# Attention block: moving the value products in front of the logits within each TensorE step

## Chip, cores and metric

The kernel runs on one core of a Trainium2 chip. The metric is the device time of one execution in microseconds (us). Three executions of the kernel before gave 1446.03, 1448.91 and 1452.91 us, with a median of 1448.91 us.

## What is computed

One decoder layer on a sequence of 1024 tokens of width 1024: adaLN modulation and RMSNorm, one input projection, two groups of attention heads, an output projection, a SwiGLU network and a last norm. The change lies in the two attention groups, which are, cut to what matters:

```python
def _stick_breaking_attention(q, k, v):            # 8 heads of 64
    z = einsum('bthd,bshd->bhts', q_block, k) * scale        # logits, 128 queries a block
    log_1m_beta = where(causal, log_sigmoid(-z), 0.0)
    tail = cumsum(log_1m_beta, axis=3, reverse=True) - log_1m_beta
    A = where(causal, exp(log_sigmoid(z) + tail), 0.0)
    out = einsum('bhts,bshd->bthd', A, v)

def _dsa_attention(...):                           # 8 heads of 64, one shared key and value
    # keys chosen per query (top 256 of an indexer's scores); here as a mask added to the logits
    logits = einsum('bthd,btkd->bhtk', q_block, k_sel) * scale - slopes * dist
    p = softmax(logits); out = p @ v_sel
```

## The kernel before

The program has two blocks with a barrier between them. The first holds the modulation, the projections and both attention groups (the function `attention`, line 993 on), the second the output projection and the channel mixer. Within a block each engine has its own instruction list, in an order written out by hand, and the lists are tied together by semaphores.

Attention goes by **rows**. Row r is one head and one block of 128 queries; there are 16 heads of 8 rows, 128 rows in all (`NR`). A head starts with its longest row (1024 keys) and ends with its shortest (128 keys), so row 8k has 1024 columns, row 8k+1 has 896, and so on. Rows 0 to 63 (`SBR` is 64) are stick breaking, rows 64 to 127 softmax.

For a stick-breaking row the work goes round the engines like this:

- TensorE writes the logits into one of three slots of PSUM, `ps_z` (`logits`, lines 1397 to 1402). They wait for the scan of the row three before, which had the slot.
- ScalarE makes two sigmoids of them, `beta` (line 1196) and 1 - beta in place (line 1198). Both stand in `betas(r)`.
- VectorE scans 1 - beta into `stick_left` (line 1306).
- GpSimd multiplies the two into `a_rows` (line 1279). There are two buffers of four rows, a **group** each, so a group waits until the group two before is transposed.

A softmax row has the matmuls of lines 1394 and 1395, one reduction on VectorE (line 1321) and one exponential on ScalarE (line 1211).

Four rows make a group, and group `gr` is worked off in **units** (gr, b), one for each block b of 128 keys: eight units for the upper four rows of a head, four for the lower four. A unit is four transposes or fewer (line 1437) into half a bank of PSUM, a copy to `aT` in SBUF by ScalarE (line 1229) or VectorE (line 1331), and one product with the values (line 1453) that adds up in `ps_o`. After a group's last product VectorE empties `ps_o` into `o_full` (line 1343, in softmax line 1346), and the first product of the next group waits for that (`od`).

`attention_plan` deals out units to steps, beginning five rows behind (`LEAD`). Steps 8k+5 to 8k+8 take two units each (an upper group), steps 8k+9 to 8k+12 one each. It also gives each unit a place: the bank `ps_at` (kind "t"), or the right half of a `ps_z` slot whose row is short. In steps 8k the three slots hold long rows, so both units go to `ps_at`, one after the other, and the second waits for the copy of the first, which ScalarE makes.

TensorE's step r is, in order: the transposes of the step's units, the logits of row r+2, the products of step r-1's units, and in softmax the spread of the row sums (line 1460). In steps 3, 19, 35 and 51 the transposes of a pair of value heads (line 1425) stand in front.

The lists of the other engines matter too. ScalarE's step r is, from line 1202 on:

```python
            if r + 1 < SBR:
                betas(r + 1)
            ...
            for n in of_step[r]:
                if not by_act(n):
                    continue
                act.wait_ge(td, n + 1)
                ...
                act.activation(aT[:, n % NA, s], place(("u", n))[:, s], ACT.Copy).then_inc(cpa, 1)
```

So the sigmoids of the next row stand ahead of the copies of this step's units. VectorE's step r is the scan (or softmax reduction) of row r, in the first three heads' last four rows also a piece of the key selection, then its copies, then `o_full` of a group that ended in step r-1. GpSimd's step is the product of row r, then pieces of the modulation (lines 1265, 1269), then low halves and sums of squares of finished outputs (lines 1289, 1295).

Of the kernel before, what the change touches and what calls it, by code (L numbers as in the profile page):

```python
# [947 lines left out]
def upper(gr):  # L948

    return 1 - gr % 2  # L950
# [42 lines left out]
def attention(nc, k, g, A, scr, p1, base):  # L993

    NZ, LEAD, VSTEP = 3, 5, 3
# [3 lines left out]
    def values_at(r):  # L999

        return r < SBR and r % (2 * NT) == VSTEP
# [6 lines left out]
    NR, STEPS = len(rows), len(of_step)  # L1008
# [64 lines left out]
    def place(e):  # L1073
        kind, x = bank[e]
        return z[:, x, HALF:SEQ] if kind == "z" else tr[:]
# [6 lines left out]
    def copied(n):  # L1082

        return cpa if by_act(n) else cpd, sum(by_act(m) == by_act(n) for m in range(n + 1))

    def left(n):
        gr, b = units[n]
        return P * max(0, b - 4 * upper(gr))
# [4 lines left out]
    def spread(r):  # L1093
        return [gr for gr in end if gr >= SBG and end[gr] == r]
# [265 lines left out]
    def tensor(pe):  # L1360
        def await_freed(e):
            if e is None:
                return
            kind, n = e
            if kind == "v":
                pe.wait_ge(v_rdy, n + 1)
            elif kind == "s":
                pe.wait_ge(sc, n - SBG + 1)
            else:
                pe.wait_ge(*copied(n))  # L1370

        def logits(r):
            h, i = rows[r]
            w, j, y, stage = P * (i + 1), h % 2, r - SBR, r // SBR
            if r == NZ - 1:
                pe.wait_ge(p1.full, p1.NALL)
            if i == NT - 1:
                if stage:
                    pe.wait_ge(d_loaded[j], 32 * ((h - NH) // 2 + 1))
                    if y == 0:  # L1380
                        pe.wait_ge(p1.kdup, 16)
                else:
                    pe.wait_ge(loaded[j], 96 * (h // 2 + 1))
            if r >= NZ:
                if r - NZ < SBR:
                    pe.wait_ge(scd, r - NZ + 1)
                else:
                    pe.wait_ge(tt, y - NZ + 1)
            await_freed(row_follows.get(r))
            block = slice(P * i, P * i + P)  # L1390
            for c in range(0, w, HALF):
                x = slice(c, min(c + HALF, w))
                if stage:
                    pe.matmul(z[:, r % NZ, x], qs[j][:, block], g.kdh[:, x], start=True, stop=False)
                    last = pe.matmul(z[:, r % NZ, x], qs[j][:, block], g.kdl[:, x], start=False, stop=True)
                else:
                    pe.matmul(z[:, r % NZ, x], qh[j][:, block], ks[j][:, x], start=True, stop=False)
                    pe.matmul(z[:, r % NZ, x], ql[j][:, block], ks[j][:, x], start=False, stop=True)
            if stage:
                last.then_inc(zr, 1)  # L1400
            else:
                pe.matmul(z[:, r % NZ, block], g.tneg[:], g.bigid[:], start=False, stop=True,
                          skip_group_check=True).then_inc(z_rdy, 1)

        pe.wait_ge(p1.kdh, 2)
        for r in range(NZ - 1):
            logits(r)

        def await_place(r, e):
            await_freed(follows[e])  # L1410
            if r + NZ - 1 < NR and bank[e] == ("z", (r + NZ - 1) % NZ) and r >= 1:
                if r - 1 < SBR:
                    pe.wait_ge(scd, r)
                else:
                    pe.wait_ge(tt, r - SBR)

        for r in range(STEPS):
            if values_at(r):
                y = r // (2 * NT)
                pe.wait_ge(v_loaded, 32 * (y + 1))  # L1420
                for x in range(2):
                    await_place(r, ("v", 2 * y + x))
                    for b in range(4):
                        for part in vt:
                            last = pe.matmul(place(("v", 2 * y + x))[:, P * b:P * b + P],
                                             part[:, P * (4 * x + b):P * (4 * x + b) + P], g.identr[:],
                                             start=(part is vt[0]), stop=(part is vt[1]))
                    last.then_inc(v_tr, 1)
            for n in of_step[r]:
                gr, b = units[n]  # L1430
                await_place(r, ("u", n))
                if gr < SBG:
                    pe.wait_ge(mul, 4 * gr + 4)
                else:
                    pe.wait_ge(ex, 4 * (gr - SBG) + 4)
                for q in range(left(n) // P, 4):
                    last = pe.transpose(place(("u", n))[:, P * q:P * q + P], a[gr % 2][:, q, P * b:P * b + P], g.ident[:])
                last.then_inc(td, 1)
            if r + NZ - 1 < NR:
                logits(r + NZ - 1)  # L1440
            for n in of_step[r - 1] if r >= 1 else ():
                gr, b = units[n]
                s = slice(left(n), HALF)
                pe.wait_ge(*copied(n))
                if b == 0:
                    if gr < SBG:
                        pe.wait_ge(v_rdy, 2 * (gr // 4) + 2)
                    elif gr == SBG:
                        pe.wait_ge(p1.vdc, 2)
                    if gr >= 1:  # L1450
                        pe.wait_ge(od, gr)
                v = vs[:, gr // 4 % 2, b] if gr < SBG else g.vd[:, b]
                pe.matmul(o[:, s], v, aT[:, n % NA, s], start=(b == 0), stop=(b == 4 * upper(gr) + 3),
                          skip_group_check=True).then_inc(vd, 1)
            for gr in spread(r):
                d = gr - SBG
                await_freed(follows["s", gr])
                pe.wait_ge(rc, d + 1)
                for b in range(4):
                    last = pe.matmul(place(("s", gr))[:, P * b:P * b + P],  # L1460
                                     rs[:, 4 * d + b:4 * d + b + 1].to_broadcast([P, P]), g.ident[:],
                                     start=True, stop=True)
                last.then_inc(sd, 1)

    p = Programs(sync, scalar, gpsimd, tensor, vector)
    p.load_head = load_head
    return p
# [1333 lines left out]
```

## Time and profile before

| what | value |
|---|---|
| median of three executions | 1448.91 us (1446.03 to 1452.91) |
| profiled execution, its own time | 1448.33 us |
| its span, first to last instruction | 1446.6 us |
| granted TensorE clock, mean over the span | 0.975 |
| TensorE matmul busy | 1341.9 us, 93% |
| VectorE, ScalarE, GpSimd busy | 1021.0, 683.7, 722.7 us |
| stick-breaking rows | about 320 to 490 us of the span |
| softmax rows | about 490 to 663 us |

The profiled execution took 1448.33 us, of which 1.7 us lie outside the span. Times in the rows are us from the start of the span. A busy share of TensorE is not its utilisation, since matmuls are pipelined and their ends are modelled; the distance between two starts tells more.

### The profile page before, as it was taken

Reading aid. Unit: us, or ns where it says so; the run is one execution under the profiler, and the core shown is the slowest. Engines: PE = TensorE matmul, PEld = TensorE weight load, DVE = VectorE, ACT = ScalarE, POOL = GpSimd, SP = SyncE. Lnnn points to the kernel's source line nnn. Section 1 sums busy time; section 2 is a strip of 40 time slices with the busy share of each in tenths; the row PEclk is TensorE's granted clock in tenths of the full one; section 3 lists DMA queues with packets and bytes.
Section 4 is the critical chain, followed back from the end, with each engine's and each line's share of the span. In section 5 each row is a group of like instructions: output and inputs, shape, how many; then the busy total and the mean of one; then the engine's idle time right before and its main releaser. Section 6 shows DMA issues by size and latency. Waiting matters only on the chain.

```text
span 1446.6 us, 18529 instructions
## 1 busy us (share of the span) xinstructions
PE 1341.9 (93%) x6181; PEld 1071.7 (74%) x6181; DVE 1021.0 (71%) x1464; ACT 683.7 (47%) x1153; POOL 722.7 (50%) x624
## 2 busy tenths in 40 slices
PE   2899999998899999997998899999999999999997
PEld 2668888776566666665876778888888888887886
DVE  4778699988867655553675986666666666368787
ACT  5456677736676655554115633222323234354332
POOL 3134454556677866550002165555555556578552
PEclk9899899998999999998999999999999999999999
DMA  9521244456533344315453244444444445989432
GB/s 326 177 63 30 88 131 130 145 175 189 131 91 100 106 114 118 86 37 197 157 170 117 87 143 163 167 168 167 168 153 145 149 144 197 356 295 327 156 110 117
DMA packets 123562, 220.20 MB, mean 152 GB/s; under 512 B 9386, under 2 KB 52500, under 8 KB 123220
## 3 DMA queue, kind: packets, MB, share of 16 engines
q1 hardware_dynamic: 123476, 219.12, 45.9%
q8 instruction: 46, 0.75, 0.2%
q14 instruction: 40, 0.33, 0.1%
HBM read 160.90 MB, written 57.93 MB: 151 GB/s over the span
## 4 chain that ended last, share of the span: by engine, by line
PE 42%; DVE 7%; issue 2%; DMA 1%; ACT 1%; POOL 0%; DVEq 0%; POOLq 0%; SPq 0%; ACTq 0%
PE ps_out L2288 26%; PE ps_out L2314 12%; PE ps_out L1641 1%; PE ps_out L1625 1%; DVE mod_acc_final L1708 1%; DMA scr_mod_final<-mod_acc_final 1%; DVE y_full L1729 1%; ACT square_junk L2206 0%; DVE x L2550 0%; DVE y_gated L1741 0%; DVE down_part L2548 0%; DVE wgu_lo L2395 0%; PE ps_out L1649 0%; DVE wo_lo_sb L1692 0%; DVE h_sum_t L2362 0%
## 5 line engine op out<-in xcount | busy, mean ns | idle before, releaser
L1985 POOL TENSOR_TENSOR wgu_lo<-wgu_raw,wgu_hi 128x512 fp32r<-128x512 f32 x66 | 97.2, 1481 | 127.6 <-ACT wgu_hi L1977 127.6
L2222 POOL TENSOR_TENSOR dn_lo<-dn_raw,dn_hi 128x512 fp32r<-128x512 f32 x77 | 126.6, 1662 | 67.4 <-ACT dn_hi L2128 67.4
L1977 ACT ACTIVATE wgu_hi<-wgu_sum 128x512 fp32r<-128x512 f32 x88 | 55.2, 632 | 200.0 <-DVE wgu_sum L2378 80.0
L2288 PE MATMUL ps_out<-h_b_t_hi,wgu_hi 128*128 128x512 f32 x352 | 138.3, 393 | 6.7 <-DVE h_b_t_lo L2366 2.6
L2288 PE MATMUL ps_out<-h_b_t_lo,wgu_hi 128*128 128x512 f32 x352 | 137.6, 391 | 0.0
L2288 PE MATMUL ps_out<-h_b_t_hi,wgu_lo 128*128 128x512 f32 x352 | 137.6, 391 | 0.0
L483 POOL TENSOR_TENSOR win_lo<-win_raw,win_hi 128x256 fp32r<-128x256 f32 (+1 forms) x84 | 66.4, 821 | 139.0 <-ACT win_hi L473 115.5
L2128 ACT ACTIVATE dn_hi<-dn_raw 128x1024 fp32r<-128x1024 f32 x77 | 81.2, 1062 | 114.4 <-PE ps_out L2314 55.7
L2314 PE MATMUL ps_out<-dn_hi 128*128 128x512 f32 x308 | 120.4, 391 | 0.0
L2314 PE MATMUL ps_out<-dn_hi,dn_lo 128*128 128x512 f32 x308 | 119.9, 389 | 0.0
L2314 PE MATMUL ps_out<-dn_lo,dn_hi 128*128 128x512 f32 x308 | 119.9, 389 | 0.0
L2446 DVE TENSOR_TENSOR dn_lo<-dn_raw,dn_hi 128x512 fp32r<-128x512 f32 x77 | 84.1, 1124 | 45.1 <-ACT dn_hi L2128 45.0
L1279 POOL TENSOR_TENSOR a_rows<-beta,stick_left 128x1024 f32<-128x1024 f32 (+3 forms) x64 | 83.6, 1314 | 49.3 <-DVE stick_left L1306 28.7
L839 DVE TENSOR_SCALAR_CACHE_REDUCE cmp_junk<-score,thr 128x768 uint8<-128x768 f32 (+3 forms) x96 | 103.7, 1131 | 1.3 <-DVE thr L863 0.2
L1985 POOL TENSOR_TENSOR wgu_lo<-wgu_sum,wgu_hi 128x512 fp32r<-128x512 f32 x40 | 60.0, 1502 | 77.5 <-ACT wgu_hi L1977 77.5
L1306 DVE TENSOR_TENSOR_SCAN stick_left<-ps_z,scan_zero 128x1024 f32<-128x1024 f32 (+3 forms) x64 | 85.5, 1344 | 11.1 <-ACT ps_z L1198 7.1
L107 PE MATMUL ps_proj<-hTh,win_hi 128*128 128x512 f32 (+1 forms) x288 | 90.2, 395 | 2.4 <-ACT proj_full L593 1.6
L107 PE MATMUL ps_proj<-hTl,win_hi 128*128 128x512 f32 (+1 forms) x288 | 89.8, 393 | 0.0
L107 PE MATMUL ps_proj<-hTh,win_lo 128*128 128x512 f32 (+1 forms) x288 | 89.5, 392 | 0.0
L631 ACT ACTIVATE cmp_junk<-score,thr 128x384 int8<-128x384 f32 (+2 forms) x93 | 66.0, 711 | 36.1 <-DVE thr L863 36.0
L2288 PEld LDWEIGHTS ps_out<-h_b_t_hi,wgu_hi 128*128 128x128 f32 x352 | 66.5, 189 | 21.5 <-issue 5.2
L2288 PEld LDWEIGHTS ps_out<-h_b_t_lo,wgu_hi 128*128 128x128 f32 x352 | 66.6, 189 | 13.7
(346 smaller groups left out, 3650.9 us busy)
## 6 DMA issues: line engine op xcount, KB each, us to landing
scr_act_sums<-act_sums SPq DMA_DIRECT2D x11, 1792.0 KB, 6.9
dn_raw<-scr_act_sums SPq DMA_DIRECT2D x77, 256.0 KB, 5.3
wmod_c<-in_w_mod_dram SPq DMA_DIRECT2D x48, 256.0 KB, 2.9
wgu_raw<-in_w_gate_dram SPq DMA_DIRECT2D x11, 1024.0 KB, 5.5
wgu_raw<-in_w_up_dram SPq DMA_DIRECT2D x11, 1024.0 KB, 5.4
wd_sums<-in_w_down_dram SPq DMA_DIRECT2D x11, 1024.0 KB, 4.8
scr_wd_sums<-wd_sums SPq DMA_DIRECT2D x11, 1024.0 KB, 4.1
dn_raw<-scr_wd_sums SPq DMA_DIRECT2D x44, 256.0 KB, 7.0
```

Source lines behind the costliest of these rows:

```text
L107: last = pe.matmul(ps[:, s], w[:, t, :], x[:, t, s], start=(t == 0 and w is wh and x is xh), stop=(t == KD - 1 and w is wl))
L483: last = pool.tensor_tensor(low[:, t:t + 2, 0:w], raw[:, n % 2, t:t + 2, 0:w], high[:, t:t + 2, 0:w].bitcast(F32), ALU.subtract)
L631: last = act.activation(junk[:, w].bitcast(mybir.dt.int8), g.score[:, w], ACT.Sign, scale=-1.0, bias=thr[:, c:c + 1].bitcast(F32), accum_o ...
L839: last = dve.tensor_scalar(junk[:, w], g.score[:, w], at(i - 2), None, op, ALU.add, accum_out=cnt[:, i - 2:i - 1])
L1279: pool.tensor_tensor(a[gr % 2][:, rows[r][1] % 4, 0:w], bt[:, r % NB, 0:w], pb[:, r % NPB, SEQ - w + 1:SEQ + 1], ALU.mult).then_inc(mul, 1)
L1306: dve.tensor_tensor_scan(pb[:, r % NPB, SEQ - w:SEQ][:, ::-1], z[:, r % NZ, 0:w][:, ::-1], zero[:].to_broadcast([P, w]), 1.0, ALU.mult, AL ...
L1985: pool.tensor_tensor(sl[slot(m, x)][:], src, sh[slot(m, x)][:].bitcast(F32), ALU.subtract).then_inc(wlp, 1)
L2128: act.activation(bh[q % NSLOT][:], braw[entry(q)][:], ACT.Copy).then_inc(dhi, 1)
L2222: pool.tensor_tensor(bl[q % NSLOT][:, 1], braw[entry(q)][:, 1], bh[q % NSLOT][:, 1].bitcast(F32), ALU.subtract).then_inc(dlw, 1)
L2288: last = pe.matmul(bank(m, b), a[s][:, t], h[x][t // 2][:, t % 2], start=(fresh and t == 0 and a is sh and h is hh), stop=(t == 3 and a is ...
L2314: last = pe.matmul(ps[:, y], a[s][:, 0, P * b:P * b + P], w[s][:, 1], start=(fresh and q % NPR == 0 and a is bh and w is bh), stop=(q % NP ...
L2446: dve.tensor_tensor(bl[q % NSLOT][:, 0], braw[entry(q)][:, 0], bh[q % NSLOT][:, 0].bitcast(F32), ALU.subtract).then_inc(dla, 1)
```

## The change

In every step of TensorE the products of the last step's units are issued ahead of the logits of row r+2 instead of behind them. Nothing is added or removed, and no other engine's list changes.

```diff
                 for q in range(left(n) // P, 4):
                     last = pe.transpose(place(("u", n))[:, P * q:P * q + P], a[gr % 2][:, q, P * b:P * b + P], g.ident[:])
                 last.then_inc(td, 1)
-            if r + NZ - 1 < NR:
-                logits(r + NZ - 1)
             for n in of_step[r - 1] if r >= 1 else ():
                 gr, b = units[n]
                 s = slice(left(n), HALF)
@@ -1452,6 +1450,8 @@
                 v = vs[:, gr // 4 % 2, b] if gr < SBG else g.vd[:, b]
                 pe.matmul(o[:, s], v, aT[:, n % NA, s], start=(b == 0), stop=(b == 4 * upper(gr) + 3),
                           skip_group_check=True).then_inc(vd, 1)
+            if r + NZ - 1 < NR:
+                logits(r + NZ - 1)
             for gr in spread(r):
                 d = gr - SBG
                 await_freed(follows["s", gr])
```

## Rows read from the trace of the kernel before

**Rows 1.** Busy time by stretch: us, PE, PEld, DVE, ACT, POOL, clock, DMA share, GB/s.
```profile
341.00:360.00 19.00, 17.37 (x87) 11.76 (x85) 16.38 (x17) 12.69 (x21) 12.27 (x9) 0.99 0.56 152
490.00:663.00 173.00, 160.70 (x843) 113.82 (x841) 89.21 (x217) 92.70 (x215) 103.53 (x91) 1.00 0.31 90
```

**Rows 2.** Waits, 341 to 490 us: total us, times, longest.
```profile
ACT beta L1196 <- PE ps_z L1402: 15.2, 22, 3.1
DVE o_full L1343 <- PE ps_o L1453: 14.0, 7, 2.0
...
PEld ps_at L1437 <- ACT aT L1229: 5.7, 7, 1.4
```

**Rows 3.** TensorE in order of time, steps 31 and 32.
```profile
412.62 1.93 PE L1453 MATMUL ps_o<-aT,sb_v 128*128 128x512 f32 x4
414.39 0.38 PE L1437 MATMUL ps_at<-ident,a_rows 128*128 128x128 f32 x2
415.25 0.33 PE L1437 MATMUL ps_at<-ident,a_rows 128*128 128x128 f32 x1 [0.47 <-ACT aT L1229]
```

**Rows 4.** ScalarE in order of time, same stretch: row 33, then step 32's copy.
```profile
412.82 0.92 ACT L1196 ACTIVATE beta<-ps_z 128x896 f32<-128x896 f32 x1 [0.61 <-PE ps_z L1402]
413.77 0.90 ACT L1198 ACTIVATE ps_z<-ps_z 128x896 f32<-128x896 f32 x1
414.81 0.38 ACT L1229 ACTIVATE aT<-ps_at 128x256 f32<-128x256 f32 x1
```

**Rows 5.** ScalarE and TensorE in order of time, step 48.
```profile
454.02 0.93 ACT L1196 ACTIVATE beta<-ps_z 128x896 f32<-128x896 f32 x1
```
```profile
454.69 0.38 PE L1437 MATMUL ps_at<-ident,a_rows 128*128 128x128 f32 x2
456.22 0.33 PE L1437 MATMUL ps_at<-ident,a_rows 128*128 128x128 f32 x1 [1.15 <-ACT aT L1229]
```

**Rows 6.** TensorE in order of time, steps 33 to 35.
```profile
417.74 0.60 PE L1437 MATMUL ps_at<-ident,a_rows 128*128 128x128 f32 x4
418.09 0.48 PE L1397 MATMUL ps_z<-sb_k_stack,sb_q_hi 128*128 128x512 f32 x1
...
418.92 0.87 PE L1453 MATMUL ps_o<-aT,sb_v 128*128 128x256 f32 x4
...
422.45 0.30 PE L1425 MATMUL ps_z<-ident_rounded,sb_vT_hi 128*128 128x128 f32 x1 [0.69 <-DVE stick_left L1306]
```

**Rows 7.** VectorE in order of time, the same steps.
```profile
419.83 0.69 DVE L1343 COPY o_full<-ps_o 64x512 f32<-64x512 f32 x1 [1.99 <-PE ps_o L1453]
420.55 1.76 DVE L1306 TENSOR_TENSOR_SCAN stick_left<-ps_z,scan_zero 128x768 f32<-128x768 f32 x1
```

**Rows 8.** TensorE in order of time, step 29.
```profile
405.86 0.63 PE L1437 MATMUL ps_at<-ident,a_rows 128*128 128x128 f32 x4 [0.99 <-POOL a_rows L1279]
```

**Rows 9.** VectorE and TensorE in order of time, step 38.
```profile
428.30 0.69 DVE L1343 COPY o_full<-ps_o 64x512 f32<-64x512 f32 x1
```
```profile
428.74 0.48 PE L1397 MATMUL ps_z<-sb_k_stack,sb_q_hi 128*128 128x512 f32 x1
```

**Rows 10.** VectorE and TensorE in order of time, steps 73 and 74 (softmax).
```profile
520.22 0.68 DVE L1346 TENSOR_TENSOR o_full<-ps_o,rsum_spread 64x512 f32<-64x512 f32 x1 [0.57 <-PE ps_o L1453]
```
```profile
520.59 0.40 PE L1395 MATMUL ps_z<-kdl,d_q_stack 128*128 128x512 f32 x1
521.05 1.10 PE L1453 MATMUL ps_o<-aT,vd 128*128 128x512 f32 x2
```

**Rows 11.** TensorE in order of time, first matmul of the second block.
```profile
668.97 0.80 PE L1625 MATMUL ps_out<-wo_hi,o_sbT_hi 128*128 128x512 f32 x1 [6.61 <-ACT wo_hi L1565]
```

**Rows 12.** An idle stretch of TensorE, and the granted clock in two stretches.
```profile
387.38 0.66 PE L1437 MATMUL ps_z<-ident,a_rows 128*128 128x128 f32 x4 [2.75 <-DVE aT L1331]
```
```profile
322.00:341.00 19.00, 11.85 (x51) 10.73 (x50) 12.18 (x12) 13.25 (x20) 11.64 (x13) 0.65 0.82 235
384.00:388.00 4.00, 1.25 (x11) 1.01 (x10) 3.97 (x4) 0.24 (x1) 3.92 (x4) 1.00 0.78 183
```

## The prediction, written before the changed kernel was run

> **What bounds the kernel now.** I read the page first for the shares, then the busy time by stretch, then the waits within the stick-breaking rows, and last every engine in order of time over single heads. By stretch [rows 1] TensorE is busy 160.70 of 173 us in softmax, with VectorE at 89.21, and 17.37 of 19 us early in the stick-breaking rows. There VectorE comes near it with 16.38, since in the first three heads it also makes the key selection. So attention is bound by TensorE, and an edit to its order is worth what it adds to or takes from the moments at which it stands still. The next block starts behind a barrier, and its first matmul comes 6.61 us after TensorE's last one [rows 11]: a microsecond won or lost by the end of attention goes to the end whole.
>
> The waits [rows 2] show where the engines meet. The 22 waits of ScalarE for logits matter most: in much of this stage its sigmoids run right behind TensorE. VectorE waits for the last product of a group seven times, 14.0 us in all, and TensorE waits for ScalarE's copy seven times. Both are once a head, and the change moves both.
>
> **What is moved.** The same matmuls run at the same cost, so the sum of their work is unchanged. The seams between kinds of matmul are new, and I cost them at nothing: the logits of step 33 start 0.35 us after its four transposes' first one [rows 6], so this seam leaves no gap, and no row shows one that does. A hidden cost would be a part of such a distance in each step; I keep 2 us of either sign for it. No DMA and no queue is touched. What changes is when others get their input: products come earlier by the length of one row's logits, logits later by the length of one step's products.
>
> **Logits later: the stall in steps 8k.** Take step 32. In step 31 the logits of row 33 are followed by the products at 412.62, and step 32's transposes start at 414.39 [rows 3]. ScalarE starts row 33's sigmoids at 412.82, that is 0.20 us after whatever TensorE issued behind the logits, having waited 0.61 us for them [rows 4]. The two sigmoids last until 413.77 + 0.90 = 414.67, and the copy of step 32's first unit, which stands behind them in ScalarE's list, starts at 414.81. It could not start sooner, because the transposes have only just ended. TensorE takes up the second unit at 415.25, 0.44 us after the copy's start, having stood still.
>
> With the products in front, the logits end where the transposes begin. So the sigmoids start at 414.39 + 0.20 = 414.59, and end 1.85 us later at 416.44. The copy starts at 416.50, and the second unit's transposes at 416.50 + 0.44 = 416.94. That is 1.69 us later than now. Queued behind this wait on TensorE are this step's products and the logits of row 34, and on VectorE the copy of the second unit, behind it the scan of row 33. Nothing else fills the time.
>
> The same pattern, with 0.61 us of waiting or thereabouts, stands in steps 8, 16, 24, 32, 40 and 56: 6 x 1.69 = 10.1 us. In step 48 the sigmoids already start late, at 454.02, and one sees what a late sigmoid does: TensorE stands still 1.15 us for the copy, where it is 0.47 in step 32 [rows 3, 5]. There the transposes start at 454.69, the sigmoids would start at 454.89, and that is 0.87 us later. Sum: **+11.0 us**. Step 64 has none of it, since no sigmoids are left. In the other steps of a head the copy is also pushed behind the sigmoids, but its unit's product comes a step later, and nothing is reused at once.
>
> The strict order of ScalarE's list is what this rests on. The Trainium skill, "PSUM — Partial Sum Buffer", section "Engine vs sequencer instructions", says so too: the queues of ScalarE, VectorE and GpSimd are first in, first out. The trace agrees: in step 48 the first transposes start at 454.69, and the second unit's only at 456.22, behind the late sigmoids and the copy. If a copy could pass, this term would be 0.
>
> **Products earlier: the group's end.** In step 33 the transposes start at 417.74, the logits at 418.09, the products at 418.92 [rows 6]. VectorE waits 1.99 us for the group's last product, empties `ps_o` at 419.83, and can only scan row 34 at 420.55 [rows 7], 2.81 us after the transposes' start. TensorE waits 0.69 us for that scan at 422.45 [rows 6]. With products in front they start about 0.44 us after the transposes (0.35 us and 0.09 for the seam, an estimate), and the scan 420.55 - 418.92 = 1.63 us behind them, at 2.07 us. So the scan comes 2.81 - 2.07 = 0.74 us sooner, counted from the step's transposes, and the wait at 422.45 (or, in odd heads, the waits for scans and for `a_rows` in the same steps) shrinks by that. The later logits do not spoil this: row 34's sigmoids would end about 1.84 us after the same transposes.
>
> This holds in steps 9, 17, 33, 41 and 49: -5 x 0.74 = -3.7 us. In the head of step 25 TensorE waits 0.99 us for GpSimd at 405.86 [rows 8]; I read that as a full GpSimd, for which an earlier scan brings nothing. In the head of step 57 it has similar work less one piece, and I leave it 0.2 us. Sum: **-3.9 us**. Both ends of this term: 0, if GpSimd is the next wait everywhere, and -7, if it takes away another 0.5 us in each of six heads, as the row of 0.69 us leaves open.
>
> **The first product of an upper group.** In step 38 VectorE empties `ps_o` until 428.30 + 0.69 = 428.99, and this is set by its copy of step 37's unit, not by the product. Today the logits of 428.74 stand in between [rows 9]. Moved in front of them, the product must wait, until about 0.14 us after that emptying: 429.13 - 428.74 = 0.39 us. In odd heads the same sum gives 0.26 by my count of those steps. Seven such places: **+2.3 us**. Behind the wait stand the logits of row 8k, and all of it goes on.
>
> **Softmax.** Here no sigmoids stand ahead of the copies, so the first term is absent. At 521.05 the first product of a lower group starts 0.46 us after the last logits' start, and right behind the `o_full` of 520.22 + 0.68 = 520.90 [rows 10]. In stick breaking 0.23 us is the pace of such matmuls, so it waits about 0.23 us. VectorE had idled 0.57 us before this `o_full` [rows 10], so with the group's last product earlier it could start at 519.65 at best and the product at 520.47. The logits of 520.59 come behind it now, and by my count TensorE then saves about 0.1 us in each of 8 heads, 0.23 at most. Against it, the wait of the paragraph above, 0 to 0.3 us a head, comes to +0.7 in all. Sum: **0 us** (between -2 and +2).
>
> **The sum.** 11.0 - 3.9 + 2.3 + 0 = +9.4 us, and 1448.33 + 9.4 = 1457.7 us for an execution like the profiled one. The median of the executions shown is 0.6 us above that one, so I say **1458 us**, 0.6% slower.
>
> **Rivals.**
>
> (a) *The stall is partly absorbed*, forecast within 0.5%. In the three heads in which VectorE is nearly full, PE's standing still could be time that it would stand still later anyway, as at 387.38 [rows 12]. If that covers 1.3 us in each of the three, the sum is 9.4 - 3.9 = +5.5, 1454 us. For it: the long wait at 387.38. Against: VectorE's copy and scan in step 8k wait for the same transposes, and so are late too.
>
> (b) *Faster.* The mechanism is the earlier emptying of `ps_o` alone. If ScalarE's copies were not held up by the sigmoids, 0.74 us in seven heads less 2.3 us for the first products would leave only -2.9. With the far ends of both gains, -7 and -2, and no wait of the first products either, it is -9: 1439 us. It decides only if the first term is gone, and the 1.15 us of step 48 speak against it.
>
> (c) *The clock falls.* TensorE would now stand still about 2.3 us at a time (414.61 to 416.94) seven times. At the start of attention the granted clock has a mean of 0.65 over 19 us, so TensorE works partly at the lower of its two levels, 1.2 instead of 2.4 GHz. At 387.38 it had stood still 2.75 us and the clock stayed at 1.00 [rows 12]; it decides if the seven shorter stalls do what this one didn't. If one stall led to a stretch like 322 to 341 us, with 19 us at 0.65 in place of 1, it would cost 19 x 0.35 = 6.7 us, and three of them 20: 1458 + 20 = 1478 us. The Trainium skill, "TensorE: Matmul & The Clock Gate", section "HAM oscillation — how this bites in real kernels", warns of such gaps between bursts; it speaks against this change, and by the 387.38 row this case does not reach it.
>
> (d) *The losses run on*, through GpSimd in odd heads and later first products: the first two terms without any recovery, 11.0 + 2.3 + 2 = +15, 1464 us.
>
> **Chances.** The forecast (+4 to +13 us) 0.65, (a) 0.17, (b) 0.07, (c) 0.04, (d) 0.07. This measurement tells 0.5%, or 7.2 us, from no change. Of the forecast's 0.65 I put 0.12 below 7.2 us. So slower by over 0.5% is 0.53 + 0.04 + 0.07 = 0.64, within 0.5% is 0.12 + 0.17 = 0.29, faster 0.07. The range that holds (a), the forecast, (d) and 3 us of scatter of single medians is 1450 to 1465 us.
>
> **What the changed profile would show.** The copies of 256 columns in steps 8k start some 2.1 us after the first transposes instead of 0.4, and TensorE's waits for ScalarE's copies rise from 7 times 0.8 to 7 times 2.3 us. The wait of `o_full` for products falls from 2.0 to about 1.2 us. First products of upper groups show waits for `o_full`. Softmax keeps its length within 2 us. The forecast is wrong if the stalls of steps 8k do not grow, or if they grow and the end of attention doesn't move.

## The result

In 14 runs each the changed kernel took 1459.7 us (1453.42 to 1465.23) and the kernel before 1449.43 us (1444.91 to 1454.41). The ratio is 1.0069, with a 95% interval of 1.0051 to 1.0088: **slower by 10.3 us**. The forecast was 1458 us, +9.4 us. The profiled execution took 1456.09 us, its span 1454.4 us, with a mean granted clock of 0.967 where it was 0.975.

The waits in the stick-breaking rows come first. In the changed kernel, 341 to 500 us (total us, times, longest):

```profile
ACT beta L1196 <- PE ps_z L1402: 51.9, 30, 5.1
PEld ps_at L1437 <- ACT aT L1229: 16.1, 9, 2.2
DVE o_full L1343 <- PE ps_o L1451: 14.6, 7, 2.8
PE ps_at L1437 <- ACT aT L1229: 14.1, 7, 2.0
```

Against [rows 2], ScalarE waits for logits 51.9 us in place of 15.2. TensorE's matmuls wait for ScalarE's copy seven times, 2.0 us each. Both are the late logits. Next TensorE of the changed kernel in order of time, steps 31 to 34, which answers to [rows 3, 6]:

```profile
417.45 1.88 PE L1451 MATMUL ps_o<-aT,sb_v 128*128 128x512 f32 x4
418.77 0.79 PE L1397 MATMUL ps_z<-sb_k_stack,sb_q_hi 128*128 128x512 f32 x1
...
420.05 0.39 PE L1437 MATMUL ps_at<-ident,a_rows 128*128 128x128 f32 x2
422.44 0.33 PE L1437 MATMUL ps_at<-ident,a_rows 128*128 128x128 f32 x1 [2.01 <-ACT aT L1229]
...
424.87 0.62 PE L1437 MATMUL ps_at<-ident,a_rows 128*128 128x128 f32 x4
425.32 0.82 PE L1451 MATMUL ps_o<-aT,sb_v 128*128 128x256 f32 x4
425.89 0.48 PE L1397 MATMUL ps_z<-sb_k_stack,sb_q_hi 128*128 128x512 f32 x1
...
428.81 0.30 PE L1425 MATMUL ps_z<-ident_rounded,sb_vT_hi 128*128 128x128 f32 x1
```

ScalarE of the changed kernel in the same steps, which answers to [rows 4]:

```profile
420.25 0.92 ACT L1196 ACTIVATE beta<-ps_z 128x896 f32<-128x896 f32 x1 [0.80 <-PE ps_z L1402]
421.20 0.90 ACT L1198 ACTIVATE ps_z<-ps_z 128x896 f32<-128x896 f32 x1
422.01 0.38 ACT L1229 ACTIVATE aT<-ps_at 128x256 f32<-128x256 f32 x1
```

In step 32 the sigmoids start 0.20 us after the transposes of 420.05, the copy stands behind both, and the second unit comes 422.44 - 420.05 = 2.39 us after the first. Before it was 415.25 - 414.39 = 0.86 us. One step later the gain is to be seen. VectorE of the changed kernel, which answers to [rows 7]:

```profile
426.18 0.70 DVE L1343 COPY o_full<-ps_o 64x512 f32<-64x512 f32 x1 [1.15 <-PE ps_o L1451]
426.90 1.76 DVE L1306 TENSOR_TENSOR_SCAN stick_left<-ps_z,scan_zero 128x768 f32<-128x768 f32 x1
```

The scan starts 426.90 - 424.87 = 2.03 us after the step's transposes, before it was 2.81, and the matmul of 428.81 no longer waits for it (0.69 us in [rows 6]).

What was not forecast is in the busy time by stretch of the changed kernel. The columns are those of [rows 1], and the clock is the third number from the end:

```profile
341.00:360.00 19.00, 16.56 (x71) 10.86 (x69) 14.50 (x14) 10.40 (x16) 10.84 (x8) 0.91 0.54 148
360.00:380.00 20.00, 15.81 (x79) 10.90 (x80) 15.98 (x19) 10.37 (x17) 10.91 (x9) 1.00 0.40 93
380.00:400.00 20.00, 15.12 (x79) 10.61 (x77) 16.51 (x17) 11.27 (x21) 13.99 (x9) 0.91 0.55 145
400.00:420.00 20.00, 19.27 (x90) 13.39 (x91) 13.12 (x16) 11.78 (x22) 15.37 (x13) 0.91 0.35 82
...
440.00:460.00 20.00, 17.44 (x81) 12.07 (x80) 13.42 (x14) 12.26 (x23) 14.76 (x12) 0.91 0.41 116
480.00:500.00 20.00, 17.48 (x80) 12.28 (x79) 12.41 (x13) 13.87 (x24) 13.49 (x11) 0.91 0.18 49
500.00:660.00 160.00, 149.40 (x798) 108.88 (x797) 86.88 (x207) 89.39 (x205) 105.57 (x93) 1.00 0.34 98
```

In the trace of before this clock is 0.99 or more in each of these stretches. Now it falls to its lower level (1.2 GHz) five times for a short stretch: behind the stalls of steps 8, 24, 40 and 56, and once, at 390 us, behind a wait for VectorE (2.44 us) that was there before (2.75 us, [rows 12]). The first one, TensorE of the changed kernel in step 8:

```profile
348.93 0.36 PE L1437 MATMUL ps_at<-ident,a_rows 128*128 128x128 f32 x1 [2.01 <-ACT aT L1229]
349.09 3.19 PE L1451 MATMUL ps_o<-aT,sb_v 128*128 128x512 f32 x4
351.50 1.17 PE L1397 MATMUL ps_z<-sb_k_stack,sb_q_hi 128*128 128x512 f32 x1
```

Four products of that shape take 3.19 us here and 1.88 us at 417.45, and the logits 1.17 in place of 0.79.

The second block starts as before, with the barrier's 6.61 us [rows 11] (TensorE of the changed kernel):

```profile
679.85 0.79 PE L1625 MATMUL ps_out<-wo_hi,o_sbT_hi 128*128 128x512 f32 x1 [6.61 <-ACT wo_hi L1565]
```

Its start moved by 679.85 - 668.97 = 10.88 us. The two spans differ only by 7.8, because the second block, which nothing in the change touches, lasted 777.65 us in the one trace and 774.53 in the other; over all traces of this study it lies between 773 and 779. That is scatter, so medians decide on totals and traces on places.

**Where the time came from.** I took from each trace when TensorE starts the first and the second unit of a step, counted from the first logits of attention (320.12 us in the trace of before, 318.89 in that of after), and subtracted the same of before. For step 32, second unit: (422.44 - 318.89) - (415.25 - 320.12) = +8.42 us. The kernels e1 to e12 are those of the experiments below. From step 64 on both units give the same number within 0.01 us, and it stands once.

| step | after | e6 | e2 | e11 | e10 | e9 |
|---|---|---|---|---|---|---|
| 8 | -0.22, +1.32 | -0.24, +1.31 | -0.38, +1.16 | +0.06, +1.61 | -0.08, +0.51 | -0.41, -0.41 |
| 16 | +2.31, +3.86 | +2.31, +3.86 | +2.80, +4.34 | +3.15, +4.70 | +2.41, +3.00 | -1.21, -1.21 |
| 24 | +4.97, +6.51 | +3.28, +4.82 | +5.90, +7.44 | +6.24, +7.78 | +3.32, +3.91 | -0.74, -0.74 |
| 32 | +6.88, +8.42 | +4.99, +6.53 | +8.34, +9.88 | +7.72, +9.26 | +4.10, +4.69 | +0.89, +0.89 |
| 40 | +7.94, +9.48 | +6.04, +7.59 | +11.53, +13.07 | +9.21, +10.76 | +5.05, +5.63 | +0.12, +0.12 |
| 48 | +10.44, +11.30 | +6.89, +7.75 | +14.69, +15.55 | +10.68, +11.55 | +5.82, +5.73 | -0.69, -0.68 |
| 56 | +10.81, +12.35 | +7.27, +8.82 | +15.51, +17.06 | +11.48, +13.03 | +6.07, +6.66 | -1.48, -1.48 |
| 64 | +13.38 | +8.36 | +18.72 | +13.02 | +6.93 | -2.19 |
| 120 | +12.34 | +7.27 | +18.78 | +13.05 | +6.95 | -3.27 |

Within a cell one reads the stall of the step, from a cell to the one under it what a head lost or gave back. In the column after, the seven cells show 6 x 1.54 and 0.86 us.

### The profile page after: what moved, and what is told of

It is laid out like the page before. It is cut to its first block, busy times and chain, and to the rows that moved or that the text cites. A ratio compares the mean times of both kernels' runs of the same rounds, so it can differ in the third digit from the quotient of the medians.

```text
span 1454.4 us, 18529 instructions
## 1 busy us (share of the span) xinstructions
PE 1345.0 (92%) x6181; PEld 1074.8 (74%) x6181; DVE 1021.2 (70%) x1464; ACT 681.4 (47%) x1153; POOL 723.1 (50%) x624
## 4 chain that ended last, share of the span: by engine, by line
PE 42%; DVE 7%; issue 2%; DMA 1%; ACT 1%; POOL 0%; DVEq 0%; POOLq 0%; ACTq 0%; SPq 0%
PE ps_out L2288 26%; PE ps_out L2314 12%; PE ps_out L1641 1%; PE ps_out L1625 1%; DVE mod_acc_final L1708 1%; DMA scr_mod_final<-mod_acc_final 1%; DVE y_full L1729 1%; ACT square_junk L2206 0%; DVE x L2550 0%; DVE y_gated L1741 0%; DVE down_part L2548 0%; DVE wgu_lo L2395 0%; PE ps_out L1649 0%; DVE wo_lo_sb L1692 0%; DVE h_sum_t L2362 0%
## 5 line engine op out<-in xcount | busy, mean ns | idle before, releaser
L1451 PE MATMUL ps_o<-aT,sb_v 128*128 128x512 f32 (+1 forms) x192 | 80.9, 533 | 1.1 <-DVE aT L1331 0.5
```

## The experiments

The theory behind the forecast, A: late logits make late sigmoids, and ScalarE's copy, behind them, holds TensorE up in steps 8k; the earlier `o_full` gives some of it back. Theory B: the loss does not come from there but is spread over all steps, through late logits and through products that wait for `o_full` (for e4: the order on ScalarE is of no matter). Theory C: the stalls are only part of the loss, and the rest is the lower clock that follows them. The expectations of e1 to e4 set A against B, those of e6 and e11 test C. All kernels are cut from the kernel before by putting its two pieces of a step into helpers, with a condition for which comes first:

```diff
-            if r + NZ - 1 < NR:
-                logits(r + NZ - 1)
-            for n in of_step[r - 1] if r >= 1 else ():
-                ...
+            first = ...             # True is the changed kernel
+            if not first:
+                next_logits(r)
+            products(r)
+            if first:
+                next_logits(r)
```

Each was timed beside the kernel before on the same chip, whose medians were 1449.26 to 1450.24 us.

**e1, softmax steps alone.**

```diff
+            first = r >= SBR
```

> Products in front only in the softmax rows (steps 64 on). By the trace of the changed kernel its softmax heads are 0.1 to 0.2 us shorter each, so -1.3 us on before in the softmax stretch and no change in stick breaking; my prediction had 0 for this part. Theory B, if late logits cost in all steps: +4 us or more.

Measured: 1449.79 against 1450.24 us, ratio 1.0005 (0.999 to 1.002). From step 64 on the changed order makes no loss, so the loss is in the stick-breaking rows.

**e2, only the steps whose products push back the logits of row 8k+1.**

```diff
+            first = r % NT == NT - 1 and r < SBR
```

> Products in front of the logits only in the steps 8k-1 of stick breaking (7, 15, ... 63), so that only the logits of the rows 8k+1 come late; everywhere else the order of before. Theory A (the late sigmoids of row 8k+1 hold back ScalarE's copy, and TensorE stands still for it in step 8k): the seven stalls are all there, so 1.5 us each and what the clock then adds, +9 to +13 us on the kernel before. Theory B (the loss is spread over all steps, as waits of products for o_full and late logits in general): an eighth of the steps brings an eighth of it, +1 to +2 us.

Measured: 1468.1 against 1450.24 us, ratio 1.0127 (1.0105 to 1.015). These seven steps alone cost 18 us, more than the whole change and more than the +9 to +13 us that theory A gave; theory B's +1 to +2 us is far off. TensorE in step 32 of this kernel, and then its stretches (columns as above):

```profile
428.01 0.33 PE L1457 MATMUL ps_at<-ident,a_rows 128*128 128x128 f32 x1 [2.01 <-ACT aT L1229]
```

```profile
400.00:420.00 20.00, 16.83 (x83) 11.68 (x82) 13.16 (x14) 12.20 (x22) 12.74 (x10) 0.91 0.18 66
420.00:440.00 20.00, 17.28 (x80) 11.61 (x79) 11.43 (x12) 11.19 (x17) 9.95 (x8) 0.91 0.38 90
440.00:460.00 20.00, 17.96 (x86) 12.35 (x84) 11.16 (x13) 14.11 (x25) 12.74 (x12) 0.91 0.53 145
```

The stall is the same 2.01 us as in the changed kernel. The stalls (10.1 us by the table) are not 18 us; the clock is at 0.91 in every one of these stretches. It fell behind five of the seven stalls. By the table another 1.6 or 1.7 us are lost between such a stall and the next step 8k (0.9 from step 24 to 32), while the head behind step 48, whose stall no fall followed, loses nothing (15.55 to 15.51).

**e3, the change in all steps but those.**

```diff
+            first = not (r % NT == NT - 1 and r < SBR)
```

> The change everywhere but in the steps 8k-1 of stick breaking, where the logits stay in front. Theory A: TensorE's waits in step 8k stay at 0.6 us (about 1.3 in step 48), the clock stays up, and of the change the gains of the earlier o_full (-3.9) and the first products' waits (+2.3) and some -1 of softmax are left: -4 to +1 us on before. Theory B: most of the change's loss remains, +8 us or more.

Measured: 1447.83 against 1450.24 us, ratio 0.9996 (0.9981 to 1.0012). The loss is gone, so theory B is refuted, and the time lies within theory A's -4 to +1 us. But theory A had said that the waits of steps 8k would stay as they were, and they did not. TensorE in step 32:

```profile
419.24 0.33 PE L1457 MATMUL ps_at<-ident,a_rows 128*128 128x128 f32 x1 [1.06 <-ACT aT L1229]
```

The copy of step 32 is still late: TensorE waits 1.06 us for it in place of 0.47 [rows 3]. e10 shows below where this comes from.

**e4, the change, with ScalarE's copies ahead of the sigmoids in steps 8k.**

```diff
+            late = r % NT == 0 and 0 < r < SBR
-            if r + 1 < SBR:
+            if r + 1 < SBR and not late:
                 betas(r + 1)
             ...
                 act.activation(aT[:, n % NA, s], place(("u", n))[:, s], ACT.Copy).then_inc(cpa, 1)
+            if late:
+                betas(r + 1)
```

> The changed kernel, and in steps 8, 16, ... 56 ScalarE makes its copy before the sigmoids of the next row instead of behind them. Theory A: the copy starts about 0.4 us after the step's first transposes, the seven stalls fall from 2.2 to 0.6 us and the clock stays up: -4 to +2 us on before. Theory B: the order on ScalarE is of no matter, the loss of about 10 us stays.

Measured: 1447.69 against 1450.24 us, ratio 0.9993 (0.9979 to 1.0008). TensorE's order is the changed one in every step, and the loss is gone all the same. ScalarE and then TensorE of this kernel in step 32:

```profile
418.78 0.38 ACT L1230 ACTIVATE aT<-ps_at 128x256 f32<-128x256 f32 x1 [1.02 <-PE ps_at L1460]
419.06 0.91 ACT L1196 ACTIVATE beta<-ps_z 128x896 f32<-128x896 f32 x1
```

```profile
418.36 0.39 PE L1460 MATMUL ps_at<-ident,a_rows 128*128 128x128 f32 x2
419.22 0.33 PE L1460 MATMUL ps_at<-ident,a_rows 128*128 128x128 f32 x1 [0.47 <-ACT aT L1230]
```

The second unit is back at 0.86 us after the first. So it is the place of the copy in ScalarE's list that turns late logits into a stall of TensorE. What the expectation had wrong is that the clock would stay up. In this trace it fell at 362, 386 and 407 us, behind waits of 2.06 and 2.44 us for VectorE's copy and of 3.04 us for GpSimd's rows, and step 64 comes 4.0 us later than before; but never behind a step 8k, and the medians show no loss.

**e5, only the steps with the last product of an upper group.**

```diff
+            first = r % NT == 1 and r < SBR
```

> Products in front only in the steps 8k+1 of stick breaking, where the upper group ends. My prediction's second term by itself: o_full and with it the scan of row 8k+2 come 0.74 us sooner, in five heads at least, -4 us (-5 if TensorE's waits in the heads of steps 25 and 57 shrink too), no stall in step 8k, full clock. Rival (o_full is not what TensorE waits for in the end): 0 us, the waits for scans only move.

Measured: 1446.7 against 1449.26 us, ratio 0.999 (0.9976 to 1.0004), so no difference is sure by the medians. In the trace, attention up to the softmax rows is 2.2 us shorter although this execution had a long stretch at the lower clock. In each of the heads 8 to 16, 32 to 40, 40 to 48, 48 to 56 and 56 to 64 it gains 0.73 to 0.80 us, in the head 24 to 32 nothing; the lower clock hides the head 16 to 24. Waits of this kernel, 341 to 490 us:

```profile
DVE o_full L1343 <- PE ps_o L1430: 8.3, 7, 1.2
```

**e6, the change, with TensorE kept at work in the stall.** Eight matmuls of 512 columns stand between the two units of a step 8k. They go into the slot that the next logits overwrite, so nothing depends on them.

```diff
             for n in of_step[r]:
+                if n == of_step[r][-1] and r % NT == 0 and 0 < r < SBR:
+                    keep_warm(r + NZ - 1, 8)
...
+            for x in range(times):
+                pe.matmul(z[:, r % NZ, 0:HALF], qh[h % 2][:, P * i:P * i + P], ks[h % 2][:, 0:HALF],
+                          start=True, stop=True)
```

> The changed kernel, and in steps 8, 16, ... 56 TensorE issues, between the two units, eight more matmuls of 512 columns into the slot that row 8k+2 will overwrite. At 0.23 us each they fill 1.9 us of the 2.3 us stall and nothing waits for them; the result is the same. Theory C (besides the stall itself, standing still costs by the lower clock that follows it, five stretches in the changed kernel's trace): the stretches at half clock after the stalls go away, and the time falls by 4 to 7 us against the changed kernel, to +3 to +6 on before. Rival (the stretches at the lower clock cost nothing, their time is absorbed by later waits, or they come for another reason): within 2 us of the changed kernel's +10.

Measured: 1453.43 against 1449.26 us, ratio 1.0034 (1.002 to 1.0048), where the change alone has 1.0069. TensorE of this kernel in step 32, and then its stretches:

```profile
422.41 0.39 PE L1467 MATMUL ps_at<-ident,a_rows 128*128 128x128 f32 x2
422.56 2.09 PE L1438 MATMUL ps_z<-sb_k_stack,sb_q_hi 128*128 128x512 f32 x8
424.81 0.33 PE L1467 MATMUL ps_at<-ident,a_rows 128*128 128x128 f32 x1 [0.16 <-ACT aT L1229]
```

```profile
400.00:420.00 20.00, 17.78 (x96) 13.18 (x95) 13.08 (x15) 11.97 (x22) 14.85 (x13) 1.00 0.36 103
...
440.00:460.00 20.00, 19.30 (x101) 13.93 (x99) 13.97 (x15) 13.68 (x24) 16.36 (x14) 1.00 0.49 132
480.00:500.00 20.00, 19.09 (x96) 13.68 (x96) 13.75 (x16) 14.75 (x26) 14.87 (x13) 1.00 0.20 54
```

The second unit comes 2.40 us after the first, just as late as in the changed kernel. Only TensorE is not idle meanwhile, and the clock stays up behind all seven of these steps; its one fall, at 368 us, follows a wait for VectorE's copy. By the medians more than half of the loss was the clock.

**e7, the kernel before, with the products between the two units of a step 8k.**

```diff
             for n in of_step[r]:
+                if n == of_step[r][-1] and r % NT == 0 and r > 0:
+                    products(r)
...
+            if not (r % NT == 0 and r > 0):
+                products(r)
```

> The order of before, but in steps 8k the products of the last step stand between the two units, where TensorE stands still for the first unit's copy. Theory A (what a step 8k costs is the distance between unit 1 and unit 2, and 1.5 us of products fill it): the 0.64 us waits of 15 steps go, -5 us in softmax and up to -4.5 in stick breaking, less what the scan of row 8k+1 then comes late: -5 to -9 us. Rival (VectorE becomes the next wait): -2 to -4 us, softmax's share alone or less.

Measured: 1455.09 against 1449.26 us, ratio 1.0043 (1.0023 to 1.0063): a miss. The stick-breaking rows are hardly shorter (168.91 us from the first logits to those of softmax, before 169.28), and the softmax rows 7.3 us longer (179.96 against 172.69 us). VectorE and then TensorE of this kernel in step 80, softmax:

```profile
540.14 1.28 DVE L1321 CUSTOM_DVE_ANT_0 a_rows<-ps_z,score,nslope 128x1024 f32<-128x1024 f32 x1 [3.92 <-PE ps_at L1459]
541.35 0.28 DVE L1331 COPY aT<-ps_at 128x128 f32<-128x128 f32 x1
```

```profile
541.69 1.16 PE L1473 MATMUL ps_at<-ident,prob_rsum 128*128 128x128 f32 x8 [0.98 <-DVE aT L1331]
543.53 0.66 PE L1459 MATMUL ps_at<-ident,a_rows 128*128 128x128 f32 x4 [0.68 <-ACT rsum_spread L1236]
```

Here the second unit is late by the products, VectorE's copy of it stands behind the reduction of row 8k, and the spread of the row sums waits for that copy. Counted as in the table, that costs 0.54 to 0.56 us a head in five of the seven heads between step 64 and step 120. In the other two, behind steps 72 and 104, it is 2.1 and 1.9 us, because the clock falls there as well. TensorE of this kernel in steps 72 and 73, and then a stretch:

```profile
519.48 1.16 PE L1473 MATMUL ps_at<-ident,prob_rsum 128*128 128x128 f32 x8 [0.99 <-DVE aT L1331]
521.32 0.96 PE L1459 MATMUL ps_at<-ident,a_rows 128*128 128x128 f32 x4 [0.68 <-ACT rsum_spread L1236]
```

```profile
520.00:540.00 20.00, 19.21 (x95) 14.02 (x94) 8.50 (x23) 10.99 (x26) 12.76 (x11) 0.91 0.44 118
```

No wait there was longer than 0.99 us, but two stand close together. In the other five heads the same two waits left the clock at 1.00.

**e8, everything that seemed good at once:** e7's middle place, products first in steps 8k+1 to 8k+5 and in softmax, and the spread ahead of the logits in steps 8k.

> What the runs so far point to: products between the two units in steps 8k, in front of the logits in steps 8k+1 to 8k+5 and in all of softmax, behind them in steps 8k-2 and 8k-1 of stick breaking, and in softmax's steps 8k the spread of the row sums ahead of the logits, so that these fill the wait for its copy (0.85 us, seven times). Theory A: the sum of the parts, -4 for o_full, -5 to -9 for the filled step 8k, -1 to -2 and -5 in softmax: -14 us, 1435 us. Rival: in stick breaking VectorE and GpSimd hold what TensorE gives back, -8 us.

Measured: 1449.77 against 1449.26 us, ratio 1.0004 (0.999 to 1.0018). Also a miss, and for e7's reason: in softmax the spread waits for VectorE's copy seven times, 11.8 us in all, and softmax took 175.87 us (before 172.69). The stick-breaking rows were no shorter either (169.63 us), with three falls of the clock in this trace.

**e9, products first in steps 8k+1 and in softmax.**

```diff
+            first = r % NT == 1 or r >= SBR
```

> Products in front in the steps 8k+1 of stick breaking and in all of softmax, logits in front elsewhere: the two parts that gained by themselves. If they add up: stick breaking as in the run with the steps 8k+1 alone, softmax 2.7 us shorter from its first logits on, -4 to -6 us on before. Rival: within 1 us of before, if the single gains were scatter.

Measured: 1444.91 against 1449.87 us, ratio 0.9972 (0.9959 to 0.9984). This beats both kernels: the early `o_full` without the stalls, and 1.1 us of softmax by the table.

**e10, products first in steps 8k+6 alone,** where the first product of an upper group is issued.

```diff
+            first = r % NT == NT - 2 and r < SBR
```

> Products in front only in the steps 8k-2 of stick breaking (6, 14, ... 62), where the first product of an upper group stands. My third term by itself: that product waits 0.26 to 0.39 us for o_full, +2.3 us. Beside it the logits of row 8k come late; if ScalarE's sigmoids of rows 8k and 8k+1 run back to back, the wait in step 8k grows from 0.75 to 1.33 us between starts, as in the run with all steps but 8k-1: another +4, so +6 us in all. Rival (the late row 8k is absorbed): +2 us.

Measured: 1454.62 against 1449.87 us, ratio 1.0036 (1.0021 to 1.0051), nearer to the +6 us than to the rival's +2. TensorE of this kernel in step 38:

```profile
436.60 1.95 PE L1430 MATMUL ps_o<-aT,sb_v 128*128 128x512 f32 x4 [0.16 <-DVE o_full L1343]
```

The wait for `o_full` is there. It and what follows it cost 0.19 to 0.36 us from one head to the next, by the table. But the stall of steps 8k grew by 0.59 us as well, since row 8k's late sigmoids run into those of row 8k+1, and this the forecast had not listed. In step 40 the sigmoids of row 41 start at 442.03, right behind a copy; before, ScalarE stood idle 0.61 us for their logits. Some 1.6 of its +6.9 us are neither: in the head 8 to 16 the clock fell, behind a wait for VectorE.

**e11, e2 with e6's extra matmuls.**

> Products in front only in the steps 8k-1, and the eight extra matmuls of 512 columns between the units of steps 8k. Theory C (the lower clock after the stalls costs time of its own): the six stretches at the lower clock go, and of the +18 us about 11 are left, the seven stalls of 1.5 us. Rival: +16 us or more.

Measured: 1459.49 against 1449.87 us, ratio 1.0066 (1.0048 to 1.0085), where e2 has 1.0127. So in e2 some 8 to 9 of 18 us were the clock. One of its stretches, which answers to the second one of e2:

```profile
420.00:440.00 20.00, 19.12 (x102) 13.80 (x101) 12.49 (x13) 12.86 (x21) 11.18 (x10) 1.00 0.39 90
```

**e12, products first in steps 8k+1 to 8k+5 and in softmax.**

```diff
+            first = 1 <= r % NT <= 5 or r >= SBR
```

> Products in front in steps 8k+1 to 8k+5 of stick breaking and in all of softmax. If the late logits of rows 8k+4 to 8k+7 find cover on ScalarE, as my prediction had it, the same time as with the steps 8k+1 and softmax, -4 to -6 us; the wait of step 8k stays at 0.75 us. Rival: they cost too, in the steps with short rows, and it is back at 0.

Measured: 1444.66 against 1449.87 us, ratio 0.9971 (0.9959 to 0.9983). The same as e9 within 0.3 us: the steps 8k+2 to 8k+5 bring nothing that the medians show; what makes the group's end early is done by 8k+1 alone.

## Why the forecast was right, and where it was not

The sum and the sign came out (1458 against 1459.7 us), and so did the mechanism of the stalls, but the terms did not add up in the way that was forecast: one, the clock, was left out of it and stood only among the rivals, and the others together came out smaller.

**The stall in steps 8k: forecast +11.0, measured +10.1 us.** Shown by e2 (it alone is enough), e3 (without it no loss) and e4 (with the copy ahead of the sigmoids no loss). Each came 1.54 us later, not 1.69, and 0.86 in step 48, where 0.87 was forecast. The late part is as forecast, 0.20 us to the sigmoids and 0.43 from copy to unit; the copy starts 422.01 - 420.25 = 1.76 us after the sigmoids' start, where the forecast took 1.91. It let the copy start 0.06 us behind the end of the second sigmoid; in the trace it starts 0.09 us ahead of that recorded end (421.20 + 0.90 = 422.10).

**The earlier `o_full`: forecast -3.9.** The scan starts 2.03 us after the step's transposes, 2.07 were forecast, and `o_full` waits 1.15 us. But it does so only where no lower clock is in the way: behind the stalls of steps 8, 24, 40 and 56 it waits 2.75 to 2.80 us, and so the sum of these waits did not fall (14.6 us, before 14.0). In e6 it is 1.15 us in all seven. The size per head is right too: e5 gains 0.73 to 0.80 us a head (0.74 forecast), and nothing in the head with GpSimd's wait. Only the last stick-breaking head, left at 0.2 in the forecast, gave as much as the others. The head of step 17 could not be read in e5, for the clock.

**The first product of an upper group: forecast +2.3.** e10 shows the wait, with 0.19 to 0.36 us a head, about 2 us in all. What it adds to the stall of the next step 8k (0.59 us) does not come on top of the change, since the stall measured there, 1.54 us, holds both. In the changed kernel the heads give back, between the stalls, 3.4 us: in e6 -0.24 to step 8, then -0.67 (once 1.67 us for its one fall of the clock are taken off, the price found below under the clock), -0.58, +0.17, -0.49, -0.70, -0.48 and -0.46. The forecast had -3.9 + 2.3 = -1.6 for that. About half a microsecond of the difference is the last head; for the rest I have no experiment.

**Softmax: forecast 0 (between -2 and +2), measured -1.0 us** from step 64 to step 120 (13.38 to 12.34), and -1.1 in e9. The wait of the first product, which I set against the gain, does not outweigh it: in e9 and in the changed kernel alike each head of softmax is 0.1 to 0.2 us shorter. The medians of e1 could not tell this from nothing; its trace has the same -1.0 us.

**The clock: the step that failed.** The forecast said that it would stay up, and gave rival (c) 0.04: "At 387.38 it had stood still 2.75 us and the clock stayed at 1.00". It did fall, behind four of the seven stalls. From the table, a fall costs about 1.7 us: from step 16 to 24 the changed kernel, which has one there, goes from +3.86 to +4.97, e6 without one from +3.86 to +3.28; from 40 to 48 it is +0.96 against -0.70. From 56 to 64 it is +1.03 against -0.46, a price of 1.5, and in e2 the heads with a fall lose 1.6 or 1.7 us that the one without does not. The one behind step 24 costs 0.2 us only, since TensorE's wait for GpSimd [rows 8] shrinks by what was lost: it is 0.4 us in the changed kernel and 1.9 in e6. In the whole the changed kernel has at step 64 13.38 - 8.36 = 5.0 us more than e6, and by the medians it costs +10.3 us without and +4.2 with the extra matmuls. So rival (c)'s mechanism was real, at a fraction of its price: a fall lasted much shorter than the 19 us at 0.65 of the start, from which I had taken it. What failed is the inference from one row. Row 387.38 shows that a stop of 2.75 us can leave the clock up, not that it will. In e5 the same wait, also 2.75 us long, is followed by the lower clock (TensorE, then the stretch, of that kernel):

```profile
383.94 1.11 PE L1457 MATMUL ps_z<-ident,a_rows 128*128 128x128 f32 x4 [2.75 <-DVE aT L1331]
```

```profile
382.00:390.00 8.00, 6.06 (x14) 3.73 (x15) 6.43 (x8) 4.11 (x7) 7.12 (x6) 0.57 1.04 251
```

The Trainium skill, "TensorE: Matmul & The Clock Gate", section "HAM oscillation — how this bites in real kernels", describes the clock being taken down again after each pause between bursts of matmuls. The pauses of its example, waits for a DMA, are longer than these, so it warned of this case less directly than the forecast's "such gaps" has it. The trace shows the same thing at 2.0 us of waiting, behind four of the seven stalls; the measurement decides, and the forecast was wrong to call this case out of reach.

**The sum.** Stalls +10.1, given back between them -3.4, softmax -1.0: +5.7 us without the clock. The falls behind stalls add 1.7 + 0.2 + 1.7 + 1.5 = 5.1, together +10.8, where the medians say +10.3. The fall at 390 us adds 1.7 in this one execution (12.5 by this sum, 12.3 by the table), but it belongs to a wait that the kernel before has too, and in e1, e5 and e9, which leave this wait as it was, the clock fell behind it; so other executions of the kernel before may well have it too. That the forecast's +9.4 came so near is luck in part: its terms without a clock were 3.7 us too high, and the clock, left out, filled the gap.

**The rivals.** (a), part of the stall absorbed, is refuted as put: the stalls of the full heads stand in the column of after as large as the others. Absorption did happen, behind step 24, but of a fall of the clock. (b), faster, is what the kernel would be without the first term, and e9 shows that size: -5.0 us by its median. (d), losses that run on, is refuted by e6: every head but that from 24 to 32 gives back 0.5 to 0.7 us.

What stays open is after which pauses the clock falls. In these traces it fell behind single waits from 1.79 us (e9, for GpSimd at 404 us) to 3.04 us (e4), and behind two of 0.99 and 0.68 us close together (e7), and it stayed up behind others of 2.0 to 2.75 us. No run here tells what decides it.

## What to carry to other kernels

When work on one engine is put in front of another piece, follow the displaced piece through the other engines' lists in order: here it was not the logits that TensorE missed but a copy that stood behind their sigmoids. Take the parts of such an edit one by one, since the step that gains (8k+1) and the step that loses (8k+7) can be had apart. And price each new pause of TensorE twice: what it lasts, and what the lower clock behind it may cost, which here was about as much again as all the rest of the change (5.1 beside 5.7 us).

## What the hardware showed that was not expected

Waits of 2.0 us in a TensorE that is otherwise nearly full were enough for the lower clock, behind four of seven in the changed kernel and five of seven in e2. Eight matmuls whose result nobody reads, put into the pause, brought 6 us back in the changed kernel (+10.3 to +4.2) and 8 to 9 us in e2, without shortening the wait itself. The same pause of 2.75 us in the same step left the clock at 1.00 in the trace of before and brought it down in that of e5. And in e7 the clock fell twice in softmax, where no wait was longer than 0.99 us.
